# Gate and up projections of three feed-forward blocks with seven block products in place of eight, and modulation sums in other places

## The chip, the core and the metric

One NeuronCore of a Trainium2 chip runs the whole program. Its engines work side by side, each through a list of instructions of its own, and wait for one another by semaphores: TensorE (PE) multiplies into PSUM, VectorE (DVE) and ScalarE (ACT) work on SBUF and PSUM, GpSimd (POOL) on SBUF, SyncE (SP) issues DMAs. The metric is the device time of one execution in microseconds, from the first instruction to the last with what lies around it.

## The reference, cut to what matters

A trunk of two layers, each a feed-forward half step, a mixer and a feed-forward half step, on 512 latent and 128 context tokens of 1024 features. The four feed-forward blocks are called ffn0 to ffn3 here (blocks 0 to 3); ffn1 to ffn3 are the ones that the change rewrites.

```python
def modulate(x, g, shift, scale):
    return rmsnorm(x, g) * (1.0 + scale) + shift

def swiglu(x, wg, wu, wd):
    return (jax.nn.silu(x @ wg) * (x @ wu)) @ wd      # wg, wu: 1024 x 2816; wd: 2816 x 1024

def ffn_half(x, m, j, g, wg, wu, wd):
    return x + 0.5 * m[:, :, j + 2] * swiglu(modulate(x, g, m[:, :, j], m[:, :, j + 1]), wg, wu, wd)

def adaln(cond, w, b):                                # m: nine shifts, scales and gates per layer
    m = jax.nn.silu(cond) @ w + b
    return m.reshape(cond.shape[0], 1, N_MOD, D_MODEL)
```

All is float32. The latent tokens use the modulation of `c`, the context tokens that of `c_ctx`.

## The kernel before

Tokens lie along the free dimension (`TOK` 640), features along the 128 partitions, so the residual stream `x` is 8 tiles of 128 x 640. Every float32 product is made of three float32r products: both operands are split into a high part (a copy to float32r) and a low part (the full value less the high one), and high x high, high x low and low x high are added in PSUM (`part_products`, L2797, L2799, L2801). Each is two matmuls, one per PSUM bank: the columns are 384 and 256, or 386 and 256 in gate and up, where two more columns in front carry the shift of the modulation through the same weights (`hh`, `hl`, 642 wide).

A weight **unit** is 1024 x 256 (gate or up) or half of a down pair. SP loads it into `raw` (two slots, `load_unit`), ACT copies the high part to `wh` (`split`, L2402), POOL subtracts to get `wl` (`split_lo`, L2351, pieces of 512 columns). A unit's load waits until the unit two before it has been split (`w_hi`, `w_lo`).

A block (`ffn`) has four stages: gate and up of six pairs of 256 columns; the down products of those 12 tiles; gate and up of five pairs; the down products of those 10 tiles. In a gate and up stage PE makes gate into `psG` and up into `psU`; DVE scales both by the norm (`rstd`; L2679, L2687), ACT takes SiLU (L2461), DVE multiplies (L2694), ACT and POOL split the product into `ah` and `al` (L2468, L2368). In a down stage PE goes over four pairs of output tiles, each in two halves of the contraction (5 or 6 tiles) so that the last gate and up pair is needed only in the second half; DVE adds the result to `x` (`residual`, L2630), and in the second down stage it also makes the next norm's input (`z_low`, L2615; ACT `z_high`, L2429) and the sum of squares (`add_squares`, L2640). PE starts an output tile once the residual of the one that used the bank before is through (`res_ok`).

**Modulation sums** ride along. `mod_w` is read in 72 units of 512 x 512 (1 MB); the first 8 are done ahead. A unit is a `mod_sum` (L2566, L2570): eight DVE instructions over 512 columns that add the weights' rows times the conditioning into `macc`; two units make one turn, after which PE transposes `macc` (`mod_turn`, eight small matmuls, L2792) and DVE reduces it and adds the bias (`mod_reduce`, L2582, L2587). `MOD_PLAN[f]` says how many units each stage of block f carries. In a gate and up pair the first sum comes before gate's result, the second between gate and up; in a down stage they come around the two residuals of an output pair (`turn` in DVE's `ffn`), and PE's transposes one output pair later, after the first half of its contraction. The order of each engine's list is written out by hand; SP's list has the modulation loads between the weight loads, and a load of unit q waits for the sum of unit q - 2 (`load_mod`).

```python
MOD_PLAN = {0: (12, 4, 10, 0), 1: (12, 0, 10, 0), 2: (12, 4, 0, 0), 3: (0, 0, 0, 0)}
```

## Time and profile before

| | us |
|---|---|
| median of 3 runs (2689.85 to 2692.28) | 2691.12 |
| span of the profiled execution | 2688.9 |
| PE busy in it | 2631.2 |
| DVE busy | 1519.5 |
| POOL busy | 1124.3 |
| ACT busy | 904.3 |

The profiled execution's own time is its span, first instruction to last; 2.2 us lie between it and the median of the runs. Busy time of PE is a union of overlapping matmuls (a matmul's record is longer than its distance to the next), so lengths are read from start to start. A timeline merges equal neighbours: "x8" are eight instructions from the first start to the last end. In brackets stands how long the engine was idle before, and what released it. Blocks 0 to 3 lie at about 40 to 535, 935 to 1410, 1410 to 1885 and 2210 to 2676 us.

### The profile page before, as it was taken

What the parts mean: (1) busy time and instruction counts of PE and PEld (TensorE: products, weight loads), DVE (VectorE), ACT (ScalarE), POOL (GpSimd) and SP (SyncE); (2) the same over time, 40 slices, a digit from 0 to 9 for tenths busy, and PEclk for the clock granted to TensorE, in tenths of its full rate; (3) what the DMA queues carried; (4) which work ended last, traced back from release to release, by engine and by line L of the source; (5) the groups of instructions that cost most, each with busy time, mean ns of one, the idle gap of its engine ahead of it and who ended that gap; (6) DMA issues with size and microseconds to landing.
All of it is one profiled execution on the core that took longest, in us unless ns stands there. A gap on an engine that the chain in (4) does not pass through costs nothing.

```text
span 2688.9 us, 45120 instructions
## 1 busy us (share of the span) xinstructions
PE 2631.2 (98%) x17931; PEld 2546.8 (95%) x17931; DVE 1519.5 (57%) x2316; ACT 904.3 (34%) x1254; POOL 1124.3 (42%) x794
## 2 busy tenths in 40 slices
PE   6999999999999999999999999999999999999998
PEld 5999999999766999999999999999998999999998
DVE  5898488425776787438948974224563562321322
ACT  4221122442665533212233321223433453321223
POOL 2454455443100445545545553445432134443452
PEclk8999999999999999999999999999999999999999
DMA  7443342321100244234334433212312112222221
GB/s 279 142 141 128 124 154 86 104 89 49 58 1 1 96 155 134 77 133 132 100 127 141 140 110 115 73 60 73 97 52 71 52 52 74 74 70 88 65 65 68
DMA packets 208174, 258.92 MB, mean 96 GB/s; under 512 B 5060, under 2 KB 166472, under 8 KB 208072
## 3 DMA queue, kind: packets, MB, share of 16 engines
q1 hardware_dynamic: 207400, 254.88, 28.7%
q10 hardware_dynamic: 672, 2.62, 0.3%
q8 instruction: 72, 1.18, 0.2%
q14 instruction: 30, 0.25, 0.0%
HBM read 253.66 MB, written 3.82 MB: 96 GB/s over the span
## 4 chain that ended last, share of the span: by engine, by line
PE 86%; issue 4%; DVE 4%; POOL 4%; ACT 2%; DMA 0%; SPq 0%; POOLq 0%; DVEq 0%; ACTq 0%
PE psU L2801 13%; PE psU L2799 13%; PE psU L2797 13%; PE psG L2797 13%; PE psG L2801 13%; PE psG L2799 13%; POOL wl L2351 3%; PE psG L1167 2%; PE psU L1167 1%; DVE hl L2615 1%; PE psU L997 1%; DVE rstd L2640 1%; PE psB L1202 1%; PE psG L997 1%; PE psB L1199 0%
## 5 line engine op out<-in xcount | busy, mean ns | idle before, releaser
L2351 POOL TENSOR_TENSOR wl<-raw,wh 128x512 fp32r<-128x512 f32 (+1 forms) x680 | 974.0, 1462 | 1349.4 <-ACT wh L2402 1289.8
L2402 ACT CAST wh<-raw 128x2048 fp32r<-128x2048 f32 (+2 forms) x182 | 321.8, 1768 | 1049.8 <-PE psU L2801 841.2
L2570 DVE SCALAR_TENSOR_TENSOR macc<-mraw,cs,macc 128x512 f32<-128x512 f32 x448 | 426.4, 1018 | 2.8 <-DMA mraw<-in_mod_w 2.6
L2797 PE MATMUL psG<-hh,wh 128*128 128x386 f32 x1744 | 405.4, 314 | 1.5 <-DVE hl L2770 1.1
L2797 PE MATMUL psU<-hh,wh 128*128 128x386 f32 x1760 | 405.1, 311 | 1.5 <-issue 1.5
L2801 PE MATMUL psU<-hh,wl 128*128 128x386 f32 x1760 | 404.7, 311 | 0.0
L2799 PE MATMUL psU<-hl,wh 128*128 128x386 f32 x1760 | 404.0, 310 | 0.0
L2801 PE MATMUL psG<-hh,wl 128*128 128x386 f32 x1744 | 401.6, 311 | 0.0
L2799 PE MATMUL psG<-hl,wh 128*128 128x386 f32 x1744 | 400.8, 311 | 0.0
L2797 PEld LDWEIGHTS psU<-hh,wh 128*128 128x128 f32 x1760 | 271.5, 190 | 3.5 <-issue 2.9
L2797 PEld LDWEIGHTS psG<-hh,wh 128*128 128x128 f32 x1744 | 270.1, 190 | 4.5 <-issue 3.1
L2799 PEld LDWEIGHTS psU<-hl,wh 128*128 128x128 f32 x1760 | 270.9, 189 | 0.0
L2801 PEld LDWEIGHTS psU<-hh,wl 128*128 128x128 f32 x1760 | 270.1, 189 | 0.0
L2799 PEld LDWEIGHTS psG<-hl,wh 128*128 128x128 f32 x1744 | 269.2, 190 | 0.0
L2801 PEld LDWEIGHTS psG<-hh,wl 128*128 128x128 f32 x1744 | 268.1, 189 | 0.0
L2687 DVE TENSOR_TENSOR af<-psU,rstd 128x386 f32<-128x386 f32 (+1 forms) x176 | 74.3, 485 | 299.5 <-PE psU L2801 299.5
L2694 DVE SCALAR_TENSOR_TENSOR af<-af,sg 128x512 f32<-128x512 f32 (+1 forms) x176 | 221.7, 1320 | 0.0
L2630 DVE SCALAR_TENSOR_TENSOR x<-psG,hgate,x 128x384 f32 (+1 forms) x144 | 54.4, 433 | 265.0 <-PE psG L2801 265.0
L2797 PE MATMUL psG<-ah,wh 128*128 128x384 f32 x704 | 161.2, 310 | 0.9 <-issue 0.5
L2801 PE MATMUL psG<-ah,wl 128*128 128x384 f32 x704 | 160.3, 309 | 0.0
L2799 PE MATMUL psU<-al,wh 128*128 128x384 f32 x704 | 160.3, 309 | 0.0
L2801 PE MATMUL psU<-ah,wl 128*128 128x384 f32 x704 | 160.2, 309 | 0.0
(590 smaller groups left out, 3570.5 us busy)
## 6 DMA issues: line engine op xcount, KB each, us to landing
mraw<-in_mod_w SPq DMA_DIRECT2D x64, 1024.0 KB, 5.1
raw<-in_ffn_w_gate SPq DMA_DIRECT2D x44, 1024.0 KB, 5.2
raw<-in_ffn_w_up SPq DMA_DIRECT2D x44, 1024.0 KB, 5.1
raw<-in_ffn_w_down SPq DMA_DIRECT2D x32, 768.0 KB, 4.3
raw<-in_ffn_w_down SPq DMA_DIRECT2D x32, 640.0 KB, 4.1
raw<-in_odd_w_in SPq DMA_DIRECT2D x12, 1024.0 KB, 5.2
raw<-in_even_w_in SPq DMA_DIRECT2D x9, 1024.0 KB, 5.1
mscale<-in_mod_w SPq DMA_DIRECT2D x4, 1024.0 KB, 10.6
```

The lines of the kernel that those rows point to most:

```text
L997: return nc.tensor.transpose(out, in_, ident[0:n, 0:n])
L1167: ins = nc.tensor.matmul(buffers(u)[:, lo:hi], q, keys, start=True, stop=True)
L1202: ins = nc.tensor.matmul(psB[:, 384:512], v, pt[:, 0, k], start=k == 0, stop=k == kn - 1)
L2351: ins = nc.gpsimd.tensor_tensor(wl[:, slot, piece], raw[:, slot, piece], wh[:, slot, piece].bitcast(F32), ALU.subtract)
L2402: nc.scalar.copy(wh[:, slot, 0:width], raw[:, slot, 0:width]).then_inc(w_hi, 1)
L2570: ins = nc.vector.scalar_tensor_tensor(out=macc[:, c], in0=mraw[:, s, k], scalar=scalar, in1=macc[:, c], op0=ALU.mult, op1=ALU.add)
L2630: ins = nc.vector.scalar_tensor_tensor(out=xt, in0=src, scalar=hg_of(i * 2 + m, c), in1=xt, op0=ALU.mult, op1=ALU.add)
L2687: ins = nc.vector.tensor_tensor(af[:, m, a0:a1], ps, rstd[:, a0:a1], ALU.mult)
L2694: ins = nc.vector.scalar_tensor_tensor(out=af[:, m, span], in0=af[:, m, span], scalar=af[:, m, c:c + 1], in1=sg[:, m, span], op0=ALU.add, ...
L2797: nc.tensor.matmul(ps, lhs_h, rhs_h[:, lo:hi], start=first, stop=False)
L2799: nc.tensor.matmul(ps, lhs_h, rhs_l[:, lo:hi], start=False, stop=False)
L2801: ins = nc.tensor.matmul(ps, lhs_l, rhs_h[:, lo:hi], start=False, stop=last)
```

## The change

In blocks 1 to 3 (`seven_ffn` on every engine, written out where the old code looped) the eleven gate and up pairs are cut into a **head** of two pairs, computed as before, and three **parts** of three pairs. In the parts a unit's weights (1024 x 256) are four blocks of 512 x 128, and the block's input (1024 x 640) is scaled and shifted once into `zf` and seen as four quarters of 512 x 320. Winograd's form of Strassen's scheme takes seven products of quarters and sums of quarters in place of eight; each is 4 k x 3 matmuls of 320 columns into one bank. The four input sums (`input_sum`) are made once per block while PE does the head's down products. The four weight sums (`first_sums`, `third_sum`, `last_sum`) and the splits of seven blocks are made for each unit, on DVE, ACT and POOL, one unit ahead. ACT and DVE take products out of the bank between them and add them up (`kept_ok`, `quad_ok`). Since norm and shift are in the input already, these units need no scaling and no shift columns.

The down products follow each of the head (4 tiles) and the parts (6 tiles each) at once, over eight output tiles each time and without halves. The modulation units are spread anew: 34, 14, 12 and 4 for the four blocks in place of 26, 22, 16 and 0. Those of a block's head ride in its two gate and up pairs, the others in the down products of its parts, where PE's transposes of a turn come after the first tile of the next output pair. Block 0 stays as it was but for its plan: its first down stage has 6 in place of 4, its second 6 in place of none.

```diff
+HT = TOK // 2
+QUAD = DT // 2 * HT
...
+HEAD_PAIRS, PART_PAIRS, N_PARTS = 2, 3, 3
+HEAD_TILES, PART_TILES = 2 * HEAD_PAIRS, 2 * PART_PAIRS
+SEVEN_FFN_UNITS = 2 * HEAD_PAIRS + 2 + N_PARTS * (2 * PART_PAIRS + 4)
+SEVEN_UNITS = N_PARTS * 2 * PART_PAIRS
...
-MOD_PLAN = {0: (12, 4, 10, 0), 1: (12, 0, 10, 0), 2: (12, 4, 0, 0), 3: (0, 0, 0, 0)}
+MOD_PLAN = {0: (12, 6, 10, 6), 1: (4, 0, 4, 4, 2), 2: (4, 0, 4, 4, 0), 3: (4, 0, 0, 0, 0)}
...
+    def block_free(engine, f, part, j, b):
+        if j:
+            engine.wait_ge(seven_mm, 7 * (seven_index(f, part, j) - 1) + b + 1)
+        elif part == 1:
+            engine.wait_ge(down_mm[1], res_base[f, 0] + (2 if b < 4 else 4))
+        else:
+            engine.wait_ge(down_mm[1], res_base[f, part - 1] + (3 if b < 4 else 4))
...
+                mods = plan[1 + part]
+                for i in range(4):
+                    down(i)
+                    if i >= 1 and 2 * (i - 1) < mods:
+                        for s in range(2):
+                            modulation(1 + part, i - 1, s)
...
+            split_lo(down_unit(f, 0, 1), (base + 1) % 2)
+            pool.wait_ge(sum_ok, 4 * f)
+            pool.wait_ge(zh_ok, DT * f)
+            for kh, i in ((0, 0), (1, 0), (1, 1)):
+                nc.gpsimd.tensor_tensor(zl[:, kh, i], zf[:, kh, i], zh[:, kh, i].bitcast(F32), ALU.subtract).then_inc(zl_ok, 1)
+            low_last_quarter(1, 0)
...
+            def input_rows(k):
+                kh, at = k // 4, k % 4 * HT
+                for i, lo, hi, c in QUAD_PIECES:
+                    t0 = i * HT + lo
+                    ins = nc.vector.scalar_tensor_tensor(out=zf[:, kh, i, at + lo:at + hi], in0=x[:, k, t0:t0 + hi - lo],
+                                                         scalar=g1[:, c, k:k + 1], in1=rstd[:, SH + t0:SH + t0 + hi - lo],
+                                                         op0=ALU.mult, op1=ALU.mult)
+                ins.then_inc(zf_ok, 1)
...
+            def input_sum_lo(s):
+                dve.wait_ge(sum_hi, 4 * (f - 1) + s + 1)
+                nc.vector.tensor_tensor(sum_l[:, s], sum_f[:, s], sum_h[:, s].bitcast(F32), ALU.subtract).then_inc(sum_lo, 1)
...
+            def unit(part, j):
+                u = seven_index(f, part, j)
+                up, q = j % 2, u // 2
+                ps, dest = ((psG, sg), (psU, af))[up]
+                more = j < 2 * PART_PAIRS - 1
+                if j and not up:
+                    last_product(part, j // 2 - 1)
+                last_sum(part, j)
+                dve.wait_ge(seven_mm, 7 * u + 2)
+                dve.wait_ge(kept_ok, 3 * u + 1)
+                nc.vector.tensor_tensor(dest[:, 0, 0:HT], quad_bank(ps, 1), dest[:, 0, 0:HT], ALU.add).then_inc(quad_ok, 1)
+                if up:
+                    dve.wait_ge(quad_ok, 3 * u + 1)
+                    dve.wait_ge(seven_silu, 3 * q + 1)
+                    st.mark(nc.vector.tensor_tensor(af[:, 0, 0:HT], af[:, 0, 0:HT], sg[:, 0, 0:HT], ALU.mult))
+                if more:
+                    first_low(part, j + 1)
+                    first_sums(part, j + 1)
+                dve.wait_ge(seven_mm, 7 * u + 5)
+                dve.wait_ge(kept_ok, 3 * u + 3)
+                nc.vector.tensor_tensor(dest[:, 1, HT:TOK], dest[:, 1, HT:TOK], quad_bank(ps, 0), ALU.subtract).then_inc(quad_ok, 1)
+                if more:
+                    sum_lows(part, j + 1, 2)
+                    third_sum(part, j + 1)
+                    sum_lows(part, j + 1, 3)
+                dve.wait_ge(seven_mm, 7 * u + 6)
+                nc.vector.tensor_tensor(dest[:, 1, 0:HT], dest[:, 1, 0:HT], quad_bank(ps, 2), ALU.subtract).then_inc(quad_ok, 1)
+                if up:
+                    dve.wait_ge(quad_ok, 3 * u + 3)
+                    dve.wait_ge(seven_silu, 3 * q + 2)
+                    nc.vector.tensor_tensor(af[:, 1, 0:TOK], af[:, 1, 0:TOK], sg[:, 1, 0:TOK], ALU.mult).then_inc(seven_prod, 1)
+                if more:
+                    sum_lows(part, j + 1, 4)
...
+            rb = res_base[f, 0]
+            gate_of(l * N_MOD + (2 if j2 == 0 else 8), 0.5, rb)
+            dve.wait_ge(zh_ok, DT * f)
+            dve.wait_ge(up_mm, old_tiles(f) + HEAD_TILES)
+            for s in range(4):
+                input_sum(s)
+                residual(s // 2, s % 2, rb)
+            for s in range(4):
+                input_sum_lo(s)
+            first_low(1, 0)
+            first_sums(1, 0)
+            residual(2, 0, rb)
+            sum_lows(1, 0, 2)
+            sum_lows(1, 0, 3)
+            residual(2, 1, rb)
+            residual(3, 0, rb)
+            residual(3, 1, rb)
+            third_sum(1, 0)
+            sum_lows(1, 0, 4)
+            for part in range(1, N_PARTS + 1):
+                for j in range(2 * PART_PAIRS):
+                    unit(part, j)
+                last_product(part, PART_PAIRS - 1)
+                rb = res_base[f, part]
+                if part == N_PARTS:
+                    st.link(nc.vector.memset(ssum, 0.0))
+                    z_consts(r + 1)
+                for i in range(4):
+                    carries = 2 * i < plan[1 + part]
+                    q0 = MOD_BASE[f, 1 + part]
+                    if carries:
+                        mod_sum(q0, i, 0)
+                    for m in range(2):
+                        residual(i, m, rb)
+                        if part == N_PARTS:
+                            z_low(r + 1, i, m)
+                    if carries:
+                        mod_sum(q0, i, 1)
+                        mod_reduce(q0, i)
+                    if part == N_PARTS:
+                        for m in range(2):
+                            add_squares(i, m, r + 1)
+                    elif i == 2:
+                        first_low(part + 1, 0)
+                        first_sums(part + 1, 0)
+                        sum_lows(part + 1, 0, 2)
+                        sum_lows(part + 1, 0, 3)
+                    elif i == 3:
+                        third_sum(part + 1, 0)
+                        sum_lows(part + 1, 0, 4)
...
+            for t in range(DT):
+                n = down_unit(f, 0, t // 4)
+                pe.wait_ge(w_lo, n + 1)
+                pe.wait_ge(res_ok[t % 2], res_base[f, 0] + t // 2)
+                pe.wait_ge((g_scaled, u_scaled)[t % 2], old_tiles(f) + HEAD_TILES)
+                for k in range(HEAD_TILES):
+                    if t == 0:
+                        pe.wait_ge(a_lo, tiles_before(f, 0) + k + 1)
+                    col = k * 2 * PAIR + t % 4 * P
+                    ins = part_products(wh[:, n % 2, col:col + P], wl[:, n % 2, col:col + P], act_hi(k), act_lo(k),
+                                        runs_alone((psG, psU)[t % 2]), k == 0, k == HEAD_TILES - 1)
+                ins.then_inc(down_mm[t % 2], 1)
...
+            def seven(ps, bank, b, rhs_h, rhs_l, first):
+                for k in range(4):
+                    lhs_h, lhs_l = part1(f, wh, b)[:, k * P:(k + 1) * P], part1(f, wl, b)[:, k * P:(k + 1) * P]
+                    cols = slice(k * HT, (k + 1) * HT)
+                    nc.tensor.matmul(quad_bank(ps, bank), lhs_h, rhs_h[:, cols], start=first and k == 0, stop=False,
+                                     skip_group_check=not first)
+                    nc.tensor.matmul(quad_bank(ps, bank), lhs_h, rhs_l[:, cols], start=False, stop=False, skip_group_check=not first)
+                    ins = nc.tensor.matmul(quad_bank(ps, bank), lhs_l, rhs_h[:, cols], start=False, stop=k == 3,
+                                           skip_group_check=not first)
+                ins.then_inc(seven_mm, 1)
...
+                seven(ps, 0, 0, zh[:, 0, 0], zl[:, 0, 0], True)
+                if begins:
+                    pe.wait_ge(zl_ok, 3 * (f - 1) + 2)
+                seven(ps, 1, 1, zh[:, 1, 0], zl[:, 1, 0], True)
+                pe.wait_ge(block_lo, 4 * u + 2)
+                pe.wait_ge(kept_ok, 3 * u + 1)
+                if begins:
+                    pe.wait_ge(sum_lo, 4 * (f - 1) + 2)
+                seven(ps, 0, 2, sum_h[:, 1], sum_l[:, 1], False)
+                pe.wait_ge(block_lo, 4 * u + 3)
+                seven(ps, 2, 3, sum_h[:, 0], sum_l[:, 0], True)
+                pe.wait_ge(block_lo, 4 * u + 4)
+                pe.wait_ge(kept_ok, 3 * u + 2)
+                if begins:
+                    pe.wait_ge(sum_lo, 4 * (f - 1) + 3)
+                seven(ps, 0, 4, sum_h[:, 2], sum_l[:, 2], False)
+                pe.wait_ge(block_plo, u + 1)
+                pe.wait_ge(kept_ok, 3 * u + 3)
+                if begins:
+                    pe.wait_ge(sum_lo, 4 * (f - 1) + 4)
+                seven(ps, 2, 5, sum_h[:, 3], sum_l[:, 3], False)
+                pe.wait_ge(w_lo, n + 1)
+                pe.wait_ge(quad_ok, 3 * u + 2)
+                if begins:
+                    pe.wait_ge(zl_ok, 3 * (f - 1) + 3)
+                seven(ps, 0, 6, zh[:, 1, 1], zl[:, 1, 1], False)
...
+                mods = plan[1 + part]
+                for i in range(4):
+                    n = down_unit(f, part, i)
+                    pe.wait_ge(w_lo, n + 1)
+                    for m in range(2):
+                        pe.wait_ge(res_ok[m], res_base[f, part] + i)
+                        if i == 0 and m == 0:
+                            pe.wait_ge(seven_silu, 3 * q1)
+                        elif i == 0:
+                            pe.wait_ge(seven_prod, 2 * q1)
+                        before = (lambda k: pe.wait_ge(a_lo, tiles_before(f, part) + 2 * (k // 2 + 1))) if i == 0 and m == 0 else None
+                        unit_tile(n % 2, m, PART_TILES, act_hi, act_lo, runs_alone((psG, psU)[m]), True, True,
+                                  before).then_inc(down_mm[m], 1)
+                        if m == 0 and i and 2 * (i - 1) < mods:
+                            mod_turn(MOD_BASE[f, 1 + part], i - 1)
```

## Rows read from the trace of the kernel before

**Rows 1.** The page: span, PE busy, granted PE clock in 40 slices (tenths).
```profile
span 2688.9 us, 45120 instructions
...
PE 2631.2 (98%) x17931; PEld 2546.8 (95%) x17931; DVE 1519.5 (57%) x2316; ACT 904.3 (34%) x1254; POOL 1124.3 (42%) x794
...
PEclk8999999999999999999999999999999999999999
```

**Rows 2.** Timeline of PE: start us, us, line, operation, shapes, count.
```profile
1199.78 0.28 PE L2799 MATMUL psG<-hl,wh 128*128 128x256 f32 x1
1199.90 0.46 PE L2801 MATMUL psG<-hh,wl 128*128 128x386 f32 x2
1200.20 0.46 PE L2797 MATMUL psG<-hh,wh 128*128 128x386 f32 x2
...
1203.75 0.46 PE L2797 MATMUL psU<-hh,wh 128*128 128x386 f32 x2
```

**Rows 3.** Chain that ended last, in attention: start us, us, what.
```profile
708.30 1.12 PE psB L1202 x10
```

**Rows 4.** Timeline of DVE, first pairs of block 1 (columns as rows 2).
```profile
943.57 1.69 DVE L2679 TENSOR_TENSOR sg<-psG,rstd 128x386 f32<-128x386 f32 x4 [0.71 <-PE psG L2801]
945.17 9.52 DVE L2570 SCALAR_TENSOR_TENSOR macc<-mraw,cs,macc 128x512 f32<-128x512 f32 x8
957.87 1.69 DVE L2687 TENSOR_TENSOR af<-psU,rstd 128x386 f32<-128x386 f32 x4 [3.17 <-PE psU L2801]
959.47 5.04 DVE L2694 SCALAR_TENSOR_TENSOR af<-af,sg 128x512 f32<-128x512 f32 x4
...
966.88 2.25 DVE L2566 TENSOR_SCALAR macc<-mraw,cs 128x512 f32<-128x512 f32 x2
...
973.03 1.68 DVE L2679 TENSOR_TENSOR sg<-psG,rstd 128x386 f32<-128x386 f32 x4
```

**Rows 5.** Timeline of POOL in the same stretch.
```profile
946.92 6.56 POOL L2351 TENSOR_TENSOR wl<-raw,wh 128x512 fp32r<-128x512 f32 x4 [7.93 <-ACT wh L2402]
959.78 5.88 POOL L2351 TENSOR_TENSOR wl<-raw,wh 128x512 fp32r<-128x512 f32 x4 [6.29 <-ACT wh L2402]
965.62 2.83 POOL L2368 TENSOR_TENSOR al<-af,ah 128x640 f32 x2
```

**Rows 6.** DVE by line: ns min/median/max, first, last start us, forms.
```profile
L2570 DVE SCALAR_TENSOR_TENSOR macc<-mraw,cs,macc x448: 733/742/1793, 52.0 to 1636.7; 128x512 f32<-128x512 f32 x150
...
L2640 DVE TENSOR_TENSOR rstd<-rstd,sg x48: 810/825/1914, 477.7 to 2676.4; 128x640 f32<-128x640 f32 x48
...
L2630 DVE SCALAR_TENSOR_TENSOR x<-psG,hgate,x x144: 331/343/620, 241.8 to 2670.9; 128x128 f32 x64, 128x384 f32 x32, 128x128 f32<-128x128 f32 x32, 128x384 f32<-128x384 f32 x16
```

**Rows 7.** Timelines of DVE and POOL, second pair of block 2.
```profile
1453.09 5.38 DVE L2570 SCALAR_TENSOR_TENSOR macc<-mraw,cs,macc 128x512 f32<-128x512 f32 x8
...
1454.69 8.67 POOL L2351 TENSOR_TENSOR wl<-raw,wh 128x512 fp32r<-128x512 f32 x4 [7.77 <-ACT wh L2402]
```

**Rows 8.** As rows 6: POOL in the mixer, ACT copies.
```profile
L562 POOL TENSOR_TENSOR wl<-raw,wh x2: 2363/2378/2394, 677.5 to 679.8; 128x1024 fp32r<-128x1024 f32 x2
...
L2468 ACT CAST ah<-af x88: 727/728/732, 77.7 to 2610.8; 128x640 f32 x86, 128x640 fp32r<-128x640 f32 x2
```

**Rows 9.** Timeline of DVE, first down stage of block 2.
```profile
1598.08 2.06 DVE L2566 TENSOR_SCALAR macc<-mraw,cs 128x512 f32<-128x512 f32 x2 [6.00 <-DMA mraw<-in_mod_w]
...
1604.04 1.13 DVE L2630 SCALAR_TENSOR_TENSOR x<-psG,hgate,x 128x384 f32 x3
...
1607.29 7.63 DVE L2570 SCALAR_TENSOR_TENSOR macc<-mraw,cs,macc 128x512 f32<-128x512 f32 x8 [1.07 <-DMA mraw<-in_mod_w]
...
1628.95 8.50 DVE L2570 SCALAR_TENSOR_TENSOR macc<-mraw,cs,macc 128x512 f32<-128x512 f32 x8
```

**Rows 10.** Timeline of DVE, second down stage of block 0.
```profile
485.96 1.14 DVE L2630 SCALAR_TENSOR_TENSOR x<-psG,hgate,x 128x384 f32 x3 [6.49 <-PE psG L2801]
```

**Rows 11.** Attention: us, busy by engine, granted clock, DMA, GB/s.
```profile
823.70:834.00 10.30, 9.56 (x33) 5.19 (x33) 5.77 (x14) 3.36 (x9) 0.96 (x1) 0.54 0.01 2
```

More of the change, by code:

```diff
@@ L75 @@
 ODD_UNITS = 1 + len(ODD_PROJ) + OUT_UNITS
-PHASE_UNITS = {"ffn0": FFN_UNITS, "even": EVEN_UNITS, "ffn1": FFN_UNITS, "ffn2": FFN_UNITS, "odd": ODD_UNITS, "ffn3": FFN_UNITS}
+PHASE_UNITS = {"ffn0": FFN_UNITS, "even": EVEN_UNITS, "ffn1": SEVEN_FFN_UNITS, "ffn2": SEVEN_FFN_UNITS, "odd": ODD_UNITS,
+               "ffn3": SEVEN_FFN_UNITS}
 PHASES = ("ffn0", "even", "ffn1", "ffn2", "odd", "ffn3")
@@ L87 @@
 for _f in range(4):
-    for _s in range(4):
+    for _s in range(len(MOD_PLAN[_f])):
         MOD_BASE[_f, _s] = _at
@@ L268, in build @@
         res_before[name] = n_res
-        if name.startswith("ffn"):
+        if name.startswith("ffn") and name != "ffn0":
+            for part in range(N_PARTS + 1):
+                res_base[int(name[3]), part] = n_res
+                n_res += 4
+        elif name == "ffn0":
             for part in (1, 3):
@@ L2292, in load @@
                                 load_mod(i * 2 + q, q % 2, mod_src_run(layer, q0 - 36 * layer, i * MOD_C, s))
-                    if part == 1 and mods == 4:
+                    if part in (1, 3) and mods:
                         if lo:
@@ L2306, in ffn_load @@
                                 weights(i, s)
-                        for i in range(2):
+                        for i in range(max(2, mods // 2)):
                             for s in range(2):
-                                modulation(i, s)
-                                weights(i + 2, s)
+                                if 2 * i < mods:
+                                    modulation(i, s)
+                                if i < 2:
+                                    weights(i + 2, s)
@@ L2843, in ffn @@
                 if part in (1, 3) and mods:
+                    assert 1 + mods // 2 <= count
                     cuts = [0, 1, 1 + mods // 2, count]
```

416 lines of the change are left out of this document (404 added, 12 removed).

## The prediction

> **What bounds the kernel now.** I read the page first: TensorE (PE) is busy 2631.2 of 2688.9 us and its clock is at the full level (2.4 GHz) in nearly every slice [rows 1]. So the change pays only through PE: by matmul time that it removes, less every new wait of PE. Next the order of time on PE inside a gate/up pair, for the pitch of matmuls; there 24 matmuls, a couple of them over 642 columns, go by in 3.55 us without a gap, across the change from gate to up [rows 2]. Then VectorE (DVE) and GpSimd (POOL) over one pair that carries modulation sums, because the change gives DVE much new work and moves those sums [rows 4, 5]. Last, the down stages of before, where the sums also ride along [rows 9, 10].
>
> In rows 4 the reader is to see how little room a carrying pair has: DVE's sum ends at 954.69 and up's matmuls free it at 957.87, 3.2 us later; the next half sum ends at 973.03 exactly when gate's results are due, with no idle before it.
>
> **Two solo prices and one rule of contention, from rows.** Eight 512-column steps of a sum take 5.38 us (0.67 each) where DVE is undisturbed, and 9.52 us where four 512-column POOL subtractions run beside them [rows 4, 5, 7]. The difference, 4.14 us, is 1.03 us per POOL instruction. DVE instructions with both operands in SBUF show a minimum and a maximum a factor of two apart (733 to 1793, 810 to 1914 ns); the one that reads PSUM does not (331 to 620 ns over its widths) [rows 6]. So I count: a stretch of SBUF work on DVE lasts its solo time plus 1.03 us per 512-column POOL instruction inside it. Check on rows 4: 1.6 + 5.38 + 4 x 1.03 = 11.1 us from 943.57, the trace has 954.69. It needn't go so: at 1453 DVE's sum ran undisturbed and POOL's four took 8.67 in place of 5.88 us [rows 5, 7]. The Trainium skill (SBUF, State Buffer; section "Who interferes with whom") states that the later of the two blocks for the whole instruction; by it both outcomes can occur, and rows 4 and 7 show one each. This is the widest unknown of the sum, and I keep both ends.
>
> **What is removed.** A unit (256 columns of gate or up) has 48 matmuls of 386 and 48 of 256 columns. 12 such couples take 3.55 us, 0.2958 each [rows 2], so a unit is 48 x 0.2958 = 14.20 us. After: 7 products x 4 k x 3 = 84 matmuls of 320 columns; by columns 0.2958 x 320/642 = 0.1474 us, 12.38 us a unit. 9 pairs x 2 units x 3 blocks = 54 units: 54 x 1.82 = **98 us less PE**. Twelve matmuls now add into one bank in a row; the nearest rows are attention's, where five in a row do so at 0.112 us for 128 f32 columns [rows 3], with nothing lost that I can see. I take no loss; 2 ns each would be 9 us.
>
> **Inside a part (six units).** Per unit, DVE has seven 512-column and one 1024-column SBUF steps, three 320-column PSUM adds and its share of the products: 7 x 0.7 + 1.2 + 3 x 0.48 + 0.9 = 8.4 us, by 825 ns for 640 columns and 1.04 ns a column [rows 6]. POOL's three instructions add 3.1. That is 11.5 of 12.4 us. Each result is wanted half a unit or more after it is made; ACT's copies and activations, 0.73 us for 640 columns [rows 8], come to some 7; weights are asked for two units ahead. I cost it at nothing; DVE's slack of 0.9 us is the cover, and gone it would cost what it is short, 54 times. Nine ends of parts: 2 us together.
>
> **Head pairs (two per block, now with four modulation units each block, and the scaled inputs for the block sums).** From gate's end DVE does: scaling 1.6, twelve input pieces (three pieces over 640 columns take 1.05 [rows 9], so 4.2), half sum 5.4, plus 4.1 for POOL: 15.3 us against 14.2 us of up. PE's transposes wait 1.1 us, twice. Then the down products need the last pair at once, where before six other tiles came first: scaling 1.6, product 1.05 (0.74 and 0.34 less overlap [rows 6]), ACT 0.73 [rows 8], POOL 1.4 [rows 5], handoffs 0.3, less transposes (1.0, a pair of 29.46 less 28.4 [rows 4]) and two tiles 1.77: 2.4, and 0.5 for the next tile. **5.1 us a block** (2 with POOL giving way; 9 with two more us for each pair).
>
> **Down products of the head (28.3 us of PE).** DVE has, from the last product at +3.7 after up's end: reduction and add 2.4 [rows 4], four input sums of 1280 columns 6.0, four residuals 4.2, four low parts 6.0, the first unit's low part and sums 2.6, and only then the residual that PE's seventh tile waits for, 1.05. PE comes to that tile at about +25. DVE's list ends at 26.0 alone, 28.9 with its wait for the fourth tile's matmuls, and POOL's four subtractions and three of 1280 columns (2.4 us for 1024 [rows 8]; 2.6 each against DVE) add 11.8, of which some 3 lie beside residuals: 34.8. **9.8 us of idle PE a block** (3.9 to 12.8).
>
> **Parts that carry four units (two in block 1, two in block 2).** 640 columns of two matmuls are 0.295 us, so an output pair of 12 tiles was 21.2 us of PE and one of 6 is 10.6. DVE from the part's end: 0.7 last product; first half sum 5.0 + 4.1 = 9.8; residuals, the second at 10.6, to 12.1; second half 5.4 + 3 x 1.03 = 8.5 (the row of before with this neighbour: 8.50 [rows 9]) to 20.6; transposes to 21.5; reduction to 23.7; half sum 28.7; residuals 30.8; half sum 6.9 to 37.7; transposes 38.6. PE then still has 1.5 output pairs, 15.9: 54.5 against 4 x 10.6 + 1.8 = 44.3. **10.2 us each**, 40.8 for four (with solo sums 5.4, with all at 8.5 13.7). On SP the weights of the fourth output pair and of the next part queue behind modulation loads that wait for the half sum at 20.6; with 6 us to land as in rows 9 and 6 for ACT and POOL they are ready near 33 and wanted at 44: nothing. The last part of block 1 has two units and the next norm's work: constants 1.6 put the first half sum's end at 11.5 and the residual at 12.7 in place of 10.6; residuals and low parts, with ACT between, reach 18.9, the second half sum 24.6, where PE has wanted it since 18.0: 2.1 and 6.6, **8.7** (5 to 11).
>
> **Block 0.** Its first down stage takes six units in place of four: the same turn of 22 us, nothing. Its second takes six where none were: an output pair of 10 tiles is 17.7 us there, 18.7 with transposes, and DVE's own work fills it up to 6.49 us [rows 10], so 11.2. A carried pair brings 6.0 + 7.6 of sums [rows 9] and 2.4 of reduction, 16.0: 8.5 too much a turn if all is in line, for three turns; the first data come 6 us late, as in rows 9; part of it lies beside DVE's waits for ACT. **18 us** (9 to 25).
>
> **The sum.** Waits: 3 x 5.1 + 3 x 9.8 + 40.8 + 8.7 + 18 + 2 = 114. Against 98 that is 16 us slower: a profiled span of 2688.9 + 16 = 2705, and the runs' median lies 2.2 above the span: **2707 us**. With all contention in DVE's favour the waits are 3 x (2 + 3.9) + 4 x 5.4 + 5 + 9 = 53, 45 us faster; with all against, 3 x 21.8 + 4 x 13.7 + 11 + 25 + 2 = 158, 60 us slower. Some 0.2% (5 us) is what a measurement of this kernel can tell from no change.
>
> **Rivals.** (1) *POOL gives way*, as in rows 7: waits of 53 to 93, so **2646 to 2686**, likeliest near 2668. For it: a DVE list without gaps, as the input low parts are, once held POOL off. Against: rows 4, 5 and two of the three sums in rows 9 show the other order, and PE's waits for the second half sum remain in either case. (2) *The clock falls too*: slower than the forecast. PE idles near 10 us in one piece three times, which no row of the FFN blocks before has; in attention a stretch with thin PE work had a mean granted clock of 0.54, mostly at 1.2 GHz, for 10.3 us [rows 11]. Three such stretches lose some 5 us each: **2722**; it decides once the idle is as long as I say. The Trainium skill (TensorE: Matmul & The Clock Gate; "HAM oscillation — how this bites in real kernels") says that an idle PE is set back to half clock and has to earn the full one again; no row before shows it inside an FFN block. (3) *Seven products aren't cheaper*: a 320-column matmul held by its bank or its weights at the 0.176 of a 386-column one makes 14.8 us a unit, a loss of 32 beside the waits: 2837. Rows 2 speak against: a 256-column one takes 0.12 start to start, in proportion. (4) *Gain and waits meet*, waits of 93 to 103: **2691**, no change.
>
> **How the numbers follow.** Forecast (slower, 2697 to 2720) 0.44; clock 0.09; seven products no cheaper 0.02; even 0.13; POOL gives way 0.32. So slower 0.55, same 0.13, faster 0.32. The range leaves out a tenth below 2655 and a tenth above 2730.
>
> **What would show it.** Right: matmuls of 320 columns at 0.147 us start to start and 12.4 us a unit; PE idle before the seventh head tile, released by DVE's residual, near 10 us; PE idle before the transposes in down stages, released by DVE's half sums; two to four us before head products. Wrong: POOL's subtractions lengthened while DVE's sums take 5.4; a unit over 13 us; or PE waiting inside units for ACT or POOL.

## The result, and the profile after

The changed kernel takes 2726.99 us (median of four runs, 2725.5 to 2727.99) beside 2691.70 for the kernel before on the same chip: a ratio of 1.0129, 95% interval 1.0115 to 1.0143. So it is slower, as forecast, by 35 us in place of 16.

The page of the changed kernel (as [rows 1]):

```profile
span 2725.6 us, 43019 instructions
...
PE 2568.2 (94%) x17283; PEld 2465.5 (90%) x17283; DVE 1917.7 (70%) x2907; ACT 1064.7 (39%) x1740; POOL 1019.1 (37%) x671
...
PEclk8999999999999999999999899999999999899999
```

PE is busy 63 us less and the span is 37 us longer: what was taken from PE's work came back as PE's waits, and more. The busy time holds some work at the lower clock too. The timeline of PE inside a unit (as [rows 2]) shows that the products became cheaper as meant:

```profile
1203.08 0.31 PE L3465 MATMUL psU<-sum_h,wh 128*128 128x320 f32 x1
1203.23 0.31 PE L3467 MATMUL psU<-sum_l,wh 128*128 128x320 f32 x1
1203.38 0.31 PE L3468 MATMUL psU<-sum_h,wl 128*128 128x320 f32 x1
```

A matmul of 320 columns starts every 0.147 us, 84 of them in 12.4 us, as predicted. The waits stand in the same view, in brackets: the heads' transposes and first down product, the head's seventh down tile, the end of a part, the transposes in parts.

```profile
1009.76 0.66 PE L3317 MATMUL psA<-ident,macc 128*128 128x128 f32 x4 [1.30 <-DVE macc L2897]
1014.44 0.55 PE L3322 MATMUL psG<-ah,wh 128*128 128x384 f32 x2 [1.82 <-POOL al L2507]
...
1044.36 0.87 PE L3322 MATMUL psG<-ah,wh 128*128 128x384 f32 x2 [9.66 <-issue]
...
1128.90 0.56 PE L3322 MATMUL psG<-ah,wh 128*128 128x384 f32 x2 [1.04 <-POOL wl L2469]
...
1149.52 0.66 PE L3317 MATMUL psA<-ident,macc 128*128 128x128 f32 x4 [3.82 <-DVE macc L2897]
...
1413.98 1.12 PE L3317 MATMUL psA<-ident,macc 128*128 128x128 f32 x4 [6.59 <-DVE macc L2897]
```

"issue" at 1044.36 hides a residual of DVE; the timelines of DVE (three lines) and POOL (the last) show it:

```profile
1028.75 12.00 DVE L3079 TENSOR_TENSOR sum_l<-sum_f,sum_h 128x1280 fp32r<-128x1280 f32 x4
1040.67 1.21 DVE L3084 TENSOR_TENSOR wl<-raw,wh 128x1024 fp32r<-128x1024 f32 x1
...
1043.13 1.13 DVE L2957 SCALAR_TENSOR_TENSOR x<-psG,hgate,x 128x384 f32<-128x384 f32 x3
...
1026.79 11.21 POOL L2537 TENSOR_TENSOR zl<-zf,zh 128x1280 fp32r<-128x1280 f32 x3 [2.11 <-DVE sum_f L3073]
```

The residual ends at 1044.26 and PE goes on at 1044.36. The last view is by windows: us, PE, PE loads, DVE, ACT and POOL busy, granted clock, DMA share, GB/s. Its last line has DVE alone (us, DVE busy, clock, DMA share, GB/s), in the units of block 1's first part.

```profile
1034.70:1044.30 9.60, 0.00 (x0) 0.00 (x0) 9.56 (x10) 1.00 (x2) 3.30 (x1) 0.65 0.00 0
1044.30:1047.90 3.60, 3.54 (x13) 3.58 (x14) 2.20 (x5) 0.14 (x1) 0.00 (x0) 0.50 0.00 0
1047.90:1051.50 3.60, 3.60 (x26) 3.60 (x26) 1.13 (x3) 0.00 (x0) 0.00 (x0) 1.00 0.00 0
1149.50:1153.70 4.20, 4.18 (x20) 4.18 (x21) 2.76 (x6) 0.00 (x0) 0.00 (x0) 0.59 0.73 230
...
1053.00:1127.00 74.00, 53.23 (x72) 1.00 0.30 97
```

In the wait the granted clock falls; the first 3.6 us of work behind it run at 0.50, that is 1.2 GHz, 13 matmuls where the next 3.6 us at full clock hold 26. The same happens behind the 3.82 us wait at 1149.5. Before, the clock records of blocks 1 to 3 have no such stretch. Blocks 1 to 3 as a whole, three lines before and three after:

```profile
927.74:1406.52 478.78, 478.72 (x3263) 478.14 (x3262) 324.74 (x420) 136.59 (x148) 239.76 (x162) 1.00 0.36 119
1406.52:1884.79 478.27, 476.30 (x3239) 475.49 (x3237) 269.10 (x363) 137.28 (x147) 230.43 (x162) 1.00 0.32 103
2204.86:2674.28 469.42, 469.35 (x3176) 468.76 (x3175) 123.93 (x195) 135.33 (x142) 211.49 (x158) 1.00 0.21 67
...
947.58:1444.05 496.47, 455.95 (x3015) 449.02 (x3013) 391.51 (x539) 189.59 (x309) 196.93 (x121) 0.97 0.30 98
1444.05:1929.50 485.45, 453.35 (x3006) 446.67 (x3005) 377.06 (x524) 191.87 (x312) 199.28 (x121) 0.98 0.29 95
2249.01:2711.03 462.02, 443.92 (x2974) 439.46 (x2973) 297.65 (x430) 189.13 (x304) 177.92 (x117) 0.99 0.23 74
```

From the records of matmuls and clock each block's length splits into PE's recorded waits, the time lost at 1.2 GHz (half of the busy time there) and the rest, work at full clock. Block 0 lies at 40.5 to 525.2 us before and at 40.3 to 543.4 after. Each cell is before / after, in us:

| block | length | work at full clock | waits | busy at 1.2 GHz |
|---|---|---|---|---|
| 0 | 484.7 / 503.1 | 480.6 / 484.7 | 2.1 / 12.9 | 4.2 / 10.9 |
| 1 | 478.8 / 496.5 | 478.7 / 446.2 | 0.1 / 40.5 | 0 / 19.4 |
| 2 | 478.3 / 485.5 | 476.3 / 445.2 | 2.0 / 32.1 | 0 / 16.4 |
| 3 | 469.3 / 462.0 | 469.2 / 440.0 | 0.1 / 18.1 | 0 / 7.9 |

Sums: work -89, waits +99.5, lost at 1.2 GHz +25: +36. A matmul's record is 0.31 us and the next begins after 0.147, so a recorded wait is some 0.16 short; for about 55 waits that is 9 us, to be moved from work to waits: -98, +108, +25.

### The profile page after: what moved, and what is told of

Same layout as the page of the kernel before. It is cut to its first block and busy times, and to the rows that moved or that the text cites. A ratio compares the mean times of both kernels' runs of the same rounds, so it can differ in the third digit from the quotient of the medians.

```text
span 2725.6 us, 43019 instructions
## 1 busy us (share of the span) xinstructions
PE 2568.2 (94%) x17283; PEld 2465.5 (90%) x17283; DVE 1917.7 (70%) x2907; ACT 1064.7 (39%) x1740; POOL 1019.1 (37%) x671
## 3 DMA queue, kind: packets, MB, share of 16 engines
q8 instruction: 121, 1.98, 0.3%
HBM read 253.66 MB, written 3.82 MB: 94 GB/s over the span
## 5 line engine op out<-in xcount | busy, mean ns | idle before, releaser
L2469 POOL TENSOR_TENSOR wl<-raw,wh 128x512 fp32r<-128x512 f32 (+1 forms) x440 | 665.4, 1542 | 921.3 <-ACT wh L2582 856.6
L3322 PE MATMUL psU<-hh,wh 128*128 128x386 f32 (+1 forms) x896 | 207.2, 312 | 2.7 <-issue 2.7
L3322 PE MATMUL psG<-hh,wh 128*128 128x386 f32 x880 | 206.7, 316 | 1.1 <-DVE hl L3293 1.1
L3326 PE MATMUL psU<-hh,wl 128*128 128x386 f32 (+1 forms) x896 | 206.0, 311 | 0.0
L3324 PE MATMUL psU<-hl,wh 128*128 128x386 f32 (+1 forms) x896 | 205.5, 310 | 0.0
L3326 PE MATMUL psG<-hh,wl 128*128 128x386 f32 x880 | 202.9, 312 | 0.0
L3324 PE MATMUL psG<-hl,wh 128*128 128x386 f32 x880 | 202.4, 311 | 0.0
L3322 PE MATMUL psG<-ah,wh 128*128 128x384 f32 (+1 forms) x560 | 135.0, 323 | 54.1 <-issue 29.5
L3465 PE MATMUL psG<-sum_h,wh 128*128 128x320 f32 x432 | 136.2, 315 | 1.2
L3468 PE MATMUL psG<-sum_h,wl 128*128 128x320 f32 x432 | 133.4, 309 | 0.0
```

Source lines behind the costliest of these rows:

```text
L2469: ins = nc.gpsimd.tensor_tensor(wl[:, slot, piece], raw[:, slot, piece], wh[:, slot, piece].bitcast(F32), ALU.subtract)
L3322: nc.tensor.matmul(ps, lhs_h, rhs_h[:, lo:hi], start=first, stop=False)
L3324: nc.tensor.matmul(ps, lhs_h, rhs_l[:, lo:hi], start=False, stop=False)
L3326: ins = nc.tensor.matmul(ps, lhs_l, rhs_h[:, lo:hi], start=False, stop=last)
L3465: nc.tensor.matmul(quad_bank(ps, bank), lhs_h, rhs_h[:, cols], start=first and k == 0, stop=False, skip_group_check=not first)
L3468: ins = nc.tensor.matmul(quad_bank(ps, bank), lhs_l, rhs_h[:, cols], start=False, stop=k == 3, skip_group_check=not first)
```

## The experiments

Theory: PE waits for DVE's list, place by place, and a longer wait brings work at 1.2 GHz with it. Rivals: the clock itself is the loss, or contention of DVE and POOL is, or DVE is so full that a wait taken away comes back elsewhere. Where nothing else is said, runs are compared with 2727 us.

The edits are shown in short: "lows 2, 3" stands for two calls, and "..." for what follows.

**Residuals first.**

```
-for s in range(4): input_sum_lo(s)
-first_low; first_sums; residual(2, 0); lows 2, 3; residual(2, 1); residual(3, 0); residual(3, 1); third_sum; ...
+input_sum_lo(0); residual(2, 0); input_sum_lo(1); first_low; residual(2, 1); first_sums; residual(3, 0)
+low 2; residual(3, 1); low 3; input_sum_lo(2); third_sum; low 4; input_sum_lo(3)
```

> VectorE's order behind the head's down products is changed: the residuals of the fifth to eighth output tiles are put between the low parts of the input sums and the low parts of the first unit's blocks, in place of behind them; the same work is done. Theory (TensorE's wait of 9.66 us at the seventh tile is nothing but VectorE's order, and what follows it at 1.2 GHz, some 3.5 us of work in each block, costs 1.75 us): 3 x (9.66 + 1.75) = 34 us go, 2693 us, and the time between the seventh tile's first matmul and the sixth tile's last falls below 1 us. Rival 1, the wait goes but the clock cost nothing: 29 us, 2698 us. Rival 2, VectorE has no room: the low parts that are now last (three of 3 us) are late for the first unit's third and fifth products, and at least half of the wait comes back there: 2710 us or more.

Measured 2710.06 us. The wait of 9.66 is gone, but two others are there (PE's timeline, block 1):

```profile
1041.63 0.53 PE L3324 MATMUL psU<-ah,wh 128*128 128x384 f32 x2 [2.09 <-issue]
...
1052.30 0.39 PE L3467 MATMUL psG<-sum_h,wh 128*128 128x320 f32 x1 [1.85 <-DVE wl L3103]
```

Of 9.66 us 5.7 went in each block, 17 in the three, and that is what the time shows; at 1.2 GHz about as much ran as before (42.7 us for 43.7 in blocks 1 to 3). The second rival's number, but its reason was open: too much work, or my new order?

**Residuals in turn.** `residual(2, 1)` goes ahead of `first_low`, `third_sum` right behind `residual(3, 1)`.

> As the run with the residuals first, but each residual of the head's down products stands ahead of the low part that held it there: the sixth ahead of the first unit's first low parts, and the third block sum right behind the eighth. Theory (the two waits of 2.09 and 1.85 us that were left there came from these two places): of the 9.66 us in each block less than 0.6 us is left in all, 3 x 9.1 = 27 us against the changed kernel, 2700 us, and 2695 us if no work at 1.2 GHz follows any more. Rival (VectorE has more work in this stretch than TensorE, so that a wait of 3 us or more stays somewhere): 2708 us or more.

Measured 2704.76 us. No wait is left at the down products; one stays in the first unit's fifth or sixth product:

```profile
1051.29 0.39 PE L3467 MATMUL psG<-sum_h,wh 128*128 128x320 f32 x1 [1.64 <-issue]
```

So 8.0 of 9.66 us are order. From the head's first down product to the end of the first part's units the three blocks are 31.6 us shorter: 24.1 are this wait, and 7.5 are work at 1.2 GHz that no longer follows it. The whole blocks don't show it: block 1 is 8.9 us shorter, block 3 10.7, block 2 only 2.9. In block 2 the waits in the parts grew by 6.6 us, by the mechanism of the filled run below: POOL begins 0.50 and 0.14 us ahead of the last half sums there, where it began 0.03 and 0.34 behind.

**Filled waits.**

```
+if t == 6: fill(56, ...)                # head's down products, ahead of the wait for residual(2, 0)
+fill(40 if part == 3 else 20, ...)      # parts, ahead of mod_turn(0); in block 1's first part of mod_turn(1) too
```

> TensorE gets matmuls of 320 columns into a bank that nobody reads, ahead of waits that it has anyway: 56 (8.2 us) ahead of the head's seventh output tile in blocks 1 to 3 (wait 9.66 us), 20 (2.9 us) ahead of the first modulation turn in the parts of blocks 1 and 2 and of the second turn in block 1's first part (waits 3.7 to 3.8 us), 40 (5.9 us) ahead of the turn in block 1's last part (wait 6.6 us). What it waits for comes as late as before. Theory (each such wait is followed by 3.4 us or more of work at 1.2 GHz, which the records show behind these places for 37 us in all): half of 37 us comes back, 18 us, so 2709 us, and the granted clock stays at 1.0 there. Rival, the stretches at 1.2 GHz cost nothing, since VectorE is what is late: 2727 us. Above 2730 us the matmuls themselves would delay something.

Measured 2725.89 us, the rival's number: the theory as I had it fell. The clock did what was wanted. In the head (PE's timeline, then the window behind):

```profile
1034.85 8.37 PE L3347 MATMUL psG<-ah,wh 128*128 128x320 f32 x56
1044.71 0.57 PE L3322 MATMUL psG<-ah,wh 128*128 128x384 f32 x2 [1.49 <-DVE x L2957]
...
1044.70:1047.90 3.20, 3.19 (x21) 3.19 (x22) 2.20 (x5) 0.14 (x1) 0.00 (x0) 1.00 0.00 0
```

Busy time at 1.2 GHz fell by 26.7 us in blocks 1 to 3, worth 13. In the heads' down products that is time won, 7.6 us in the three blocks (block 3, where nothing else was filled, is 3.0 us shorter), and in block 1's last part too, 2.7. But in blocks 1 and 2 waits and fillings together are 9.5 us longer than the waits were. Of the four parts with four units one is 1.1 us shorter, and the others are 2.6, 2.5 and 3.4 longer. In block 1's second part (PE's timeline) the next waits grew, 0.77 to 2.30 and 0.71 to 1.84 us:

```profile
1288.73 0.53 PE L3322 MATMUL psG<-ah,wh 128*128 128x384 f32 x2 [2.30 <-DVE x L2957]
1297.62 0.66 PE L3317 MATMUL psA<-ident,macc 128*128 128x128 f32 x4 [1.84 <-DVE macc L2897]
```

In these parts DVE is the bound, and slow work of PE lies beside DVE's sums: a faster clock only makes PE wait at the next place. The second wait came 2.6 us later against the part's start, and why is seen in the sum ahead of it (DVE, POOL), first in the changed kernel, then filled:

```profile
1291.87 5.38 DVE L2897 SCALAR_TENSOR_TENSOR macc<-mraw,cs,macc 128x512 f32<-128x512 f32 x8
...
1291.88 9.00 POOL L2469 TENSOR_TENSOR wl<-raw,wh 128x512 fp32r<-128x512 f32 x3 [12.77 <-ACT wh L2582]
```

```profile
1289.55 8.02 DVE L2897 SCALAR_TENSOR_TENSOR macc<-mraw,cs,macc 128x512 f32<-128x512 f32 x8
...
1289.04 4.66 POOL L2469 TENSOR_TENSOR wl<-raw,wh 128x512 fp32r<-128x512 f32 x3 [12.24 <-ACT wh L2582]
```

The same two lists: once POOL waits (9.00 us) and DVE runs alone, once DVE pays 2.64 us. The three parts that grew are those where it went from the first to the second, by 2.5 to 2.7 us each. In these last half sums of a part it goes by who begins. The traces of five runs (the changed kernel, the two on residuals, this one and the next) have twenty of them. Where POOL began 0.12 us or more ahead, ten times, DVE took 7.6 to 8.4 us. Where POOL began between 0.04 ahead and 0.34 behind, ten times, DVE took 5.38 and POOL waited. It is no rule for other places: in the second half sum of a part POOL begins 0.31 to 0.33 behind, and all twenty took DVE 8.45 to 8.50. So shifts below a microsecond make a part some 3 us longer or shorter, and the edits ahead of it made such shifts.

**GpSimd later.**

```
+pool.wait_ge(sum_lo, 4 * f)             # ahead of the three zl
```

> The changed kernel with one wait more: GpSimd begins the three low parts of the inputs (11.2 us) only when VectorE has done its four low parts of the input sums. Theory (VectorE's four take 12.0 us in place of some 6 because GpSimd's run beside them on the same memory port): VectorE's four take 5.9 us (the only one that ran alone in the last runs took 1.48 us), the wait at the seventh tile falls from 9.66 to about 3.5 us, GpSimd's three are still in time for the first unit, and 3 x 6.1 = 18 us go: 2709 us, 2704 us if the work at 1.2 GHz behind the wait goes too. Rival (3.0 us are VectorE's own price of these instructions): the wait stays, GpSimd's are later, 2727 us or more.

Measured 2726.26 us, the rival's number, with half of the theory's rows (DVE, POOL, PE):

```profile
1030.13 5.69 DVE L3080 TENSOR_TENSOR sum_l<-sum_f,sum_h 128x1280 fp32r<-128x1280 f32 x4
...
1037.59 3.25 DVE L3094 TENSOR_TENSOR raw<-raw,wsum 128x512 f32<-128x512 f32 x1
...
1035.99 10.94 POOL L2538 TENSOR_TENSOR zl<-zf,zh 128x1280 fp32r<-128x1280 f32 x3 [12.76 <-DVE sum_l L3080]
...
1041.99 0.87 PE L3323 MATMUL psG<-ah,wh 128*128 128x384 f32 x2 [5.91 <-issue]
```

Without POOL beside them DVE's four take 5.69 us in place of 12.00: the price is contention. But the price moved with POOL's work: a 512-column sum that takes 0.69 alone now takes 3.25, and two more take 2.35 and 3.40. A POOL instruction of 1280 columns costs DVE 1.7 to 2.7 us wherever DVE stands; by the forecast's 1.03 for 512 it would be 2.6. PE's wait fell by 3.75 us in each block, 11 in the three, and the heads' down products are 7.7 us shorter. Block 1's parts are 5.1 us shorter too, most of it in the first, where POOL gave way. Most of both was lost again: in block 2 the parts' second transposes wait 2.93 and 3.77 us (0.74 and 0.71 before the edit), 7.5 us in its parts in all, and 3 us went to the second layer's mixer, with work at 1.2 GHz at its start and near its end.

**Block 0 alone**, in the kernel before.

```
-MOD_PLAN = {0: (12, 4, 10, 0), 1: (12, 0, 10, 0), 2: (12, 4, 0, 0), 3: (0, 0, 0, 0)}
+MOD_PLAN = {0: (12, 6, 10, 6), 1: (12, 0, 10, 0), 2: (8, 0, 0, 0), 3: (0, 0, 0, 0)}
```

> The kernel before with one part of the change: block 0 carries 12, 6, 10 and 6 modulation units in its four parts (before: 12, 4, 10, 0), and block 2's gate and up stage 8 in place of 16 units in two parts; all products are still eight. Theory (the second down stage waits 10.8 us for VectorE's sums, 6.8 us of its work then runs at 1.2 GHz and costs 3.4 us, four more turns cost 3.6 us, and block 2 gives four turns and about 1.5 us of waiting back): 2691.7 + 17.8 - 5 = 2704 us, with block 0 longer by 17 to 18 us. Rival, block 0's 18 us in the changed kernel come from elsewhere (loads that block 1's new layout needs, code): 2690 to 2694 us.

Measured 2706.24 us, 15.2 above the kernel before (2691.01). Block 0 is 18.6 us longer, block 2 4.2 shorter. Of the 18.6, 9.3 are waits, 5.1 are lost at 1.2 GHz, and 4.2 are four more turns. In the changed kernel block 0 is 18.4 longer, so the moved sums explain it by themselves.

**Sums cut.**

```
-for k in range(MOD_K):                  # 4 of 16 instructions for a pair of units, blocks 1 to 3
+for k in ((s * (MOD_K - 1),) if short else range(MOD_K)):
```

> The changed kernel with the modulation sums of blocks 1 to 3 cut to 4 of their 16 vector instructions for a pair of units (12 of the 16 products of the pair are left out, so the modulation values are not the reference's); turns, loads and reductions stay. Theory (VectorE's sums hold TensorE in these parts for 34 us in all, in the heads for about 8, and the work at 1.2 GHz behind these waits costs about 15): 57 us go, 2670 us, and the granted clock falls only behind the three waits at the head's down products. Rival, the waits are contention of VectorE and GpSimd for SBUF, which stays with shorter sums, so that half of it comes back: 2699 us.

Measured 2673.18 us, 54 less, 57 expected. The waits in parts are gone but for the 1.05 us at each end and one of 1.98; the 9.66 in the heads stay to 0.01 us. The clock fell behind these, as expected, and also behind 2.3 us waits at the first down product of blocks 1 and 2. The two causes are apart: the head's list on one side, the modulation sums on the other.

**Sums in the units.** Nothing is left out; a part's first pair of sums is spread over its units, the second over the down stage.

```
+some(steps, 1 to 3)                     # in the units: one to three of the 16 instructions at a place
+mod_turn(q0)                            # ahead of the down stage, in place of behind its second pair's first tile
+residual(i, m); some(steps, 4 or 5)     # the second pair's sums between residuals
```

> The changed kernel with the modulation sums of the five parts that carry them placed otherwise, all of them still done: the sixteen instructions of a part's first pair are put one to three at a time into the second to sixth unit, its turn ahead of the part's down stage; the second pair's stand between the residuals, its turn behind the last output pair's first tile. Theory (VectorE has 1 to 4 us free in each unit, and TensorE's 34 us of waits for sums and 5 of the six 1.05 us at the parts' ends are order alone): 39 us of waits go and 15 us of work at 1.2 GHz with them: 2673 us. Rival (VectorE's free time in the units is not free, since its sums for the next unit come late behind a sum that runs beside GpSimd): half comes back as waits within the units, 2700 us.

Measured 2693.30 us, 34 less. All waits for sums within the parts are gone. What stays is at their ends, where six sum instructions stood in the last unit (PE's timeline):

```profile
1130.84 0.66 PE L3354 MATMUL psA<-ident,macc 128*128 128x128 f32 x4 [1.91 <-DVE macc L2921]
```

and waits of 0.17 us in two units of each such part. The waits went by 25 us where I expected 39, most of the rest at these ends (1.9 to 2.2 us, five times), and the loss at 1.2 GHz by 8.5 where I expected 15. The rival's waits within the units are 1.7 us in all.

**All three**: residuals in turn, sums in the units, the heads' two turns a little later.

> Residuals in turn and sums in the units together, and in the head the two turns are moved behind a piece of the next tile (the first behind two eighths of the second pair's first tile, the second ahead of the third step of the first down product, where TensorE waits anyway). Theory: 27 us, 39 us, 3 x 3 us in the heads and 22 us of work at 1.2 GHz go: about 2630 us, 61 us below the kernel before. Rival (VectorE is the bound of the blocks now, and the waits only move): above 2670 us.

Measured 2660.25 us, a ratio of 0.9891 to the kernel before (0.9874 to 0.9907), and 30 above the theory: two of its terms had fallen short by 25 in their own runs (22 for 27, 34 for 54). In the head the two waits for turns are gone, but one grew from 1.82 to 3.56:

```profile
1014.52 0.56 PE L3361 MATMUL psG<-ah,wh 128*128 128x384 f32 x2 [3.56 <-POOL al L2511]
```

That is the rival in small: in the head DVE's list is the bound (two pairs with sums and scaled inputs), and what PE no longer waits for in one place it waits for in the next. The head's waits fell by 1.3 us a block, where 3 were expected.

**The last sum first, sums from the first unit on.**

```
+last_sum(1, 0)                          # behind third_sum, ahead of lows 3 and 4
-UNIT_STEPS = [(0, 0, 0), (2, 0, 1), (1, 1, 0), (2, 0, 1), (1, 1, 0), (3, 0, 3)]
+UNIT_STEPS = [(1, 0, 1), (2, 0, 1), (1, 1, 0), (2, 0, 1), (1, 1, 0), (3, 0, 1)]
```

> The run with all three, with two places mended: the first unit's last block sum stands ahead of the low parts for its third to fifth products (ScalarE's copies wait for it, and the fifth product for them: 1.65 us in each block), and a part's sixteen sum instructions begin one unit earlier, so that four in place of six stand in its last unit (TensorE waits 1.90 us for the turn there, five times, and 0.32 us behind it). Theory (order alone): 3 x 1.5 and 5 x 1 us go, 2651 us. Rival (VectorE is as full in the other units, whose waits of 0.16 us grow): 2658 us or more.

Measured 2650.30 us, a ratio of 0.9854 (0.9837 to 0.9870): this beats both kernels, by 41 and 77 us. Its page and its blocks 1 to 3 by windows:

```profile
span 2647.5 us, 43019 instructions
...
PE 2551.1 (96%) x17283; PEld 2452.2 (93%) x17283; DVE 1926.6 (73%) x2907; ACT 1065.9 (40%) x1740; POOL 1010.1 (38%) x671
...
PEclk8999999999999999999999999999999999999999
```

```profile
945.23:1402.45 457.22, 447.77 (x3015) 441.91 (x3014) 397.30 (x539) 190.45 (x309) 191.80 (x121) 1.00 0.32 107
1402.45:1860.98 458.53, 446.35 (x3007) 440.91 (x3005) 380.42 (x524) 192.38 (x312) 191.41 (x121) 1.00 0.31 100
2183.36:2632.92 449.56, 441.88 (x2975) 437.36 (x2974) 295.86 (x430) 188.90 (x304) 182.09 (x117) 1.00 0.24 76
```

DVE is busy as long as in the changed kernel (1926.6 us for 1917.7), and PE's waits in blocks 1 and 2 are 9.4 and 12.2 us where they were 40.5 and 32.1. The ends of the parts that carry sums fell to 0.63 us. The wait in the first unit stayed in blocks 1 and 2 (2.00 us) and fell to 0.58 in block 3. There DVE's add of gate's first product ends at 2284.5, behind the last low part; in block 1 a modulation sum of 1.50 us stands between the two, and ScalarE's SiLU, which waits for the add, holds the copies that the fifth product needs.

**The plan back.** As the run before it, with block 0 relieved.

```
-MOD_PLAN = {0: (12, 6, 10, 6), 1: (4, 0, 4, 4, 2), 2: (4, 0, 4, 4, 0), 3: (4, 0, 0, 0, 0)}
+MOD_PLAN = {0: (12, 4, 10, 2), 1: (4, 0, 4, 4, 4), 2: (4, 0, 4, 4, 4), 3: (4, 0, 0, 0, 0)}
```

> The run before it with block 0's modulation units at 12, 4, 10 and 2 in place of 12, 6, 10 and 6, and the six units taken from it in the last parts of blocks 1 (4 in place of 2) and 2 (4 in place of 0). Theory (block 0's 18 us are its own sums, and the last parts have room when the sums are spread over the units): block 0 falls by 14 us or more, three turns of 0.9 us are added behind it, 2640 us. Rival (in a block's last part VectorE also has the next norm's low parts and squares, so that the second pair's sums make TensorE wait 5 us or more there, as the 6.6 us in the changed kernel's block 1): 2650 us or more.

Measured 2661.17 us: the rival. Block 0 fell by 9.7 us, and blocks 1 and 2 rose by 9.4 and 13.4. In a block's last part DVE has low parts of the next norm too, and the residuals come late behind sums (PE, then DVE):

```profile
1376.52 0.53 PE L3363 MATMUL psG<-ah,wh 128*128 128x384 f32 x2 [2.19 <-DVE x L2986]
1386.02 0.56 PE L3363 MATMUL psU<-ah,wh 128*128 128x384 f32 x2 [2.45 <-DVE x L2986]
...
1378.44 6.48 DVE L2921 SCALAR_TENSOR_TENSOR macc<-mraw,cs,macc 128x512 f32<-128x512 f32 x5
1384.84 1.12 DVE L2986 SCALAR_TENSOR_TENSOR x<-psU,hgate,x 128x384 f32<-128x384 f32 x3
```

## Why the prediction was right in its sign and short in its size

The forecast was 98 us less work against 114 of waits. Each term beside what the trace has; "measured" is recorded waits, 0.16 for each, and half the busy time at 1.2 GHz behind them.

| term | forecast | measured |
|---|---|---|
| work removed | 98 | 98 |
| head pairs, three blocks | 15.3 | 19.7 (14.6 + 1.9 + 3.2) |
| head's down products, three | 29.4 | 35.5 (29.0 + 0.5 + 6.0) |
| parts with four units, four | 40.8 | 42.9 (30.1 + 3.2 + 9.6) |
| last part of block 1 | 8.7 | 12.2 (8.7 + 0.5 + 3.0) |
| other ends | 2 | 6 |
| block 0 | 18 | 15 (10.9 + 1 + 3.3) |
| sum of the waits | 114 | 131 |

131 less 98 is 33 of the 36 us by which the four blocks grew. Nearly all of the rest is nine waits of 0.13 us inside units, each with its 0.16.

- **Unit price and units.** Right: 0.147 us, 12.4 us a unit, and no wait above 0.13 us for ACT or POOL inside a unit. Rival 3 is out. But DVE's load was put too high: 11.5 us a unit, with 0.9 to spare, where the line of DVE alone above has it busy 53.2 of 74.0 us, 8.9 a unit with 3.5 to spare. The forecast didn't hang on it; the repair did, since the sums found their place there.
- **Head's down products.** The mechanism and the size were right, 9.66 for 9.8, and that 8.0 of it are DVE's order and not its amount is shown by the two runs on the residuals. The close match has some luck in it: contention took 7.3 us of the 8.8 forecast, and DVE stood 1.6 us waiting for PE, which was not in the sum. What the term lacked is what comes behind the wait: 1.8 to 2.2 us in each block, lost at 1.2 GHz.
- **Parts with four units.** Forecast 10.2 each, measured 14.1, 9.3, 9.3 and 10.2. I had it all as idle time; a quarter of it is slow work. It makes no difference there, since DVE sets the end, as the filled waits showed. The price of contention came from rows 4, so that its check on rows 4 was none; it held all the same where DVE pays (8.46 us for eight steps beside three POOL instructions, forecast 8.5), and the parts with 6.8, 6.8 and 6.5 us of waits in place of 10.0 are those whose last half sum took 5.38, where POOL gave way.
- **The clock** was the step that failed: the sum had it at nothing. I kept it as rival 2, gave it to the three waits near 10 us alone, at 5 us each where 1.8 to 2.2 were lost, and held it for unlikely (0.09). It fell behind all nine waits of 3.7 us and more in the changed kernel's blocks 1 to 3, and behind some shorter ones: 54.6 us of work in the four blocks ran at 1.2 GHz (4.2 before), so 25 were lost. The Trainium skill (TensorE: Matmul & The Clock Gate; "HAM oscillation — how this bites in real kernels") speaks of an idle PE that falls to half clock and has to earn the full one again; the trace agrees, with 0.65 in the wait and 0.50 for 3.6 us behind it. The loss adds to the time where PE is the bound behind the wait: in the heads' down products (9.2 us, 3.2 of them in the first product of blocks 2 and 3) and in block 1's last part (3.0), some 12 us. The filled waits gave back 7.6 and 2.7 of these, and the residuals in turn 7.5 of the 9.2. That is most of the 17 by which the waits were undersized.
- **Ends of parts.** Two us for nine was too low: PE waits 1.05 us at each, for the low part of the first down weights, which POOL ends at 1128.85 when PE begins at 1128.90. The five with sums are inside the terms above; the four others and 1.2 more at the end of block 2 make 6.
- **Head pairs.** 1.37, 1.30, 1.82 and 0.37 us for 1.1, 1.1, 2.4 and 0.5: right within 0.3 a block, but for the clock.
- **Block 0.** 18 was the right growth of the block, for the wrong parts: 10.9 of waits, 3.3 of clock and 4 of turns that moved there. In the sum the turns cancel, since blocks 1 and 2 have six fewer and block 3 two more.
- **Rival 1** (POOL gives way) happened in single sums and not in the rest, as [rows 4, 7] had it. I had no rule for which; the order of their starts decides it in the last half sum of a part, and not in its second one.

What stays open: why a start of POOL 0.31 us behind the sum makes DVE pay in one place and one of 0.34 behind makes POOL wait in another, and why waits of 1.3 and 1.82 us in the heads of blocks 2 and 3 were followed by work at 1.2 GHz while the same waits in block 1 were not.

## What to carry to other kernels

Fewer matmuls pay only if the engine that prepares the operands has the time: here 98 us were taken from TensorE and VectorE got 400 us more work, in places where TensorE waits for it. The repair was order, not less work: what another engine waits for goes first, and work without a reader is cut into single instructions and put where its engine is idle anyway. Price a wait with what follows it at the lower clock, and ask whether the engine that made it is still the bound there, because then a faster clock gives nothing back. And look at single stages as well as the whole time: 7.7 us won in the heads with GpSimd later were lost again in parts that the edit didn't touch.

## What the runs showed of the hardware

Not expected: the loser of the contention between VectorE and GpSimd isn't fixed. The same sums beside the same three subtractions took 5.38 us with POOL at 9.00, where POOL began 0.01 us behind the sum, and 8.02 us with POOL at 4.66, where it began 0.51 ahead. Moving POOL's work later doesn't take the price away; it puts it on the VectorE instructions that are then due (0.69 to 3.25 us). And a long wait of TensorE costs more than its length where TensorE is the bound behind it: 13 matmuls in the 3.6 us behind the 9.66 us wait, 26 in the next 3.6.
